# Attention scores of the second kind of head: two products of 128 rows and two of 32 rows

**Profile.** How to read it: one execution, slowest core, us unless ns; L and a number is a source line. 1 busy time by engine, 2 the same in 40 slices (tenths; PEclk the granted TensorE clock), 3 DMA queues, 4 the chain that set the end, 5 groups by cost and what they waited for, 6 DMA issues and landing times. The chain is left out here.

```text
span 2992.6 us, 56058 instructions
## 1 busy us (share of the span) xinstructions
PE 2826.5 (94%) x20084; PEld 2619.8 (88%) x20084; DVE 1820.7 (61%) x3158; ACT 1479.4 (49%) x2701; POOL 684.4 (23%) x1247
## 2 busy tenths in 40 slices
PE   8999899999999999999999999999965999999994
PEld 7888698999998888887999999988844999999994
DVE  6777767888887777676334334433345555555555
ACT  4333336888887777677223223321222445544443
POOL 0000013444443333334000000000013233332331
PEclk9999898999999999999999999999976999999997
DMA  6556592202113224443757564456655898889977
GB/s 212 158 157 191 152 377 86 71 24 72 50 33 93 75 74 108 102 125 99 225 137 228 160 203 132 144 174 197 190 138 141 198 207 199 201 203 209 207 161 260
DMA packets 529044, 461.87 MB, mean 154 GB/s; under 512 B 53458, under 2 KB 464802, under 8 KB 528880
## 3 DMA queue, kind: packets, MB, share of 16 engines
q1 hardware_dynamic: 510256, 411.74, 48.0%
q0 software_dynamic: 16256, 47.89, 7.5%
q10 hardware_dynamic: 2368, 0.16, 0.0%
HBM read 315.57 MB, written 144.14 MB: 154 GB/s over the span
## 5 line engine op out<-in xcount | busy, mean ns | idle before, releaser
L1576 DVE TENSOR_REDUCE t_peak<-t_s_ps 128x1 f32<-128x1024 f32 (+2 forms) x276 | 336.8, 1221 | 84.8 <-PE t_s_ps L1388 83.9
L1388 PE MATMUL t_s_ps<-t_k,t_q 96*128 96x512 f32 (+2 forms) x1392 | 379.0, 402 | 4.8 <-ACT t_probs L1492 4.8
L1840 PE MATMUL c_acc<-c_tokens,c_w_hi 128*128 128x260 f32 x2048 | 373.0, 283 | 4.5 <-DVE c_w_lo L1913 4.5
L1601 DVE TENSOR_TENSOR t_pt_lo<-t_tp,t_pt_hi 128x512 fp32r<-128x512 f32 x552 | 336.4, 650 | 36.1 <-ACT t_pt_hi L1522 35.5
L1522 ACT CAST t_pt_hi<-t_tp 128x512 fp32r<-128x512 f32 x552 | 284.7, 565 | 113.0 <-PE t_tp L1418 112.0
L1840 PEld LDWEIGHTS c_acc<-c_tokens,c_w_hi 128*128 128x128 f32 x2048 | 316.8, 189 | 4.8 <-issue 4.8
L1492 ACT ACTIVATE t_probs<-t_s_ps,t_bias 128x1024 f32<-128x1024 f32 (+2 forms) x276 | 308.2, 1117 | 22.8 <-POOL t_bias L1655 8.1
L2445 PE MATMUL e_gu<-e_x_hi,w_hi 128*128 128x260 f32 x1024 | 293.7, 287 | 0.9 <-DVE e_x_lo L2650 0.9
L2445 PE MATMUL e_gu<-e_x_lo,w_hi 128*128 128x260 f32 x1024 | 289.9, 283 | 0.0
L1840 PE MATMUL c_acc<-c_tokens,c_w_lo 128*128 128x260 f32 x1024 | 289.8, 283 | 0.0
L2445 PE MATMUL e_gu<-e_x_hi,w_lo 128*128 128x260 f32 x1024 | 289.6, 283 | 0.0
(11 more groups left out here) (299 smaller groups left out, 6569.2 us busy)
## 6 DMA issues: line engine op xcount, KB each, us to landing
c_raw<-in_w_in SPq DMA_DIRECT2D x64, 512.0 KB, 5.6
w_raw<-in_w_gate SPq DMA_DIRECT2D x64, 512.0 KB, 6.9
w_raw<-in_w_up SPq DMA_DIRECT2D x64, 512.0 KB, 9.3
w_raw<-in_w_down SPq DMA_DIRECT2D x64, 512.0 KB, 4.5
c_tokens<-o_t SPq DMA_DIRECT2D x32, 520.0 KB, 6.7
c_tokens<-hn_t SPq DMA_DIRECT2D x16, 1040.0 KB, 9.3
r_mt<-mix_t SPq DMA_DIRECT2D x32, 512.0 KB, 5.2
mix_t<-c_out_hi SPq DMA_DIRECT2D x32, 260.0 KB, 2.1
```

Of the source, the lines that this page charges most:

```text
L1388: ins = pe.matmul(s_ps[0:r, n % 2, half * 512:(half + 1) * 512], query(n, a), key(n, c, half * 512, (half + 1) * 512), start=(at == 0), st ...
L1576: dve.tensor_reduce(peak[0:r, b % 2, i:i + 1], s_ps[0:r, n % 2, :], AX_X, ALU.max).then_inc(peak_done, 1)
L1601: dve.tensor_tensor(pt_lo[span], tp[:, f % RING, :].rearrange("p (t n) -> p t n", t=4)[:, :, 0:r], pt_hi[span].bitcast(F32), ALU.subtract) ...
L1840: pe.matmul(acc[:, b, mixer, 0:W], w[:, parity, mixer, k, :], tokens[t % 2][:, part, k, cols], start=(k == 0 and at == 0), stop=(k == DK - ...
```

**Starting point.**

| what | before |
|---|---|
| median of the runs | 2997.29 us |
| the profiled execution's own time | 2994.37 us |
| its span, mean granted clock | 2992.6 us, 0.972 |
| TensorE (PE) busy | 2826.5 us, 94% |
| units of the second kind: 870 to 1405 us | 535 us, PE busy 527.43, VectorE 384.65, ScalarE 390.49 |
| PE waiting for `t_k` loads in that stretch | 7.5 us in all, 7 times, the longest 5.6 us |
| DMA engines busy in that stretch | 0.34, 89 GB/s |
| score products there (L1388), 512 columns over 96 rows | 768 of full chunks, 399 ns each in the mean |

**Reference program.**

```python
def attend_mla(qb):
    qn, qr = qb[..., :MLA_NOPE_DIM], qb[..., MLA_NOPE_DIM:]
    s = (jnp.einsum('bqhd,bkhd->bhqk', qn, k_nope, preferred_element_type=jnp.float32)
         + jnp.einsum('bqhd,bkd->bhqk', qr, k_rope, preferred_element_type=jnp.float32)) * scale_m
    p = jax.nn.softmax(s, axis=-1).astype(v_m.dtype)
    o = jnp.einsum('bhqk,bkhd->bqhd', p, v_m)
```

**Change tried.** The six products of a chunk (three passes, two halves of 512 keys) become two passes over 128 rows and one last pair of products over 32 rows. The queries lie in three layouts of 128, 128 and 96 rows, the keys in two of 128 rows, with 32 key rows of the second 512 keys in a further place. The last pair reads rows 32 to 63 for the first half and rows 64 to 95 for the second. The scores against the meta tokens stay two products. A unit's load becomes 26 transfers.

```diff
+    def far_keys(self, p):
+        return self.q[p][NOPE:QK_M, 3 * TOK:3 * TOK + SEQ // 2]
     def load_qk(self, sp, scr, u):
...
+            one, two, three = (q[:, i * TOK:(i + 1) * TOK] for i in range(3))
+            for stacked in (one, two):
+                put_straight(stacked[0:NOPE, :], 0, 0, nope)
+                put_rotated(stacked[rotated, :], 0)
+            put_rotated(one[extra, :], 1)
+            put_straight(two[extra, :], 1, 0, low)
+            put_straight(three[0:NOPE, :], 1, 0, nope)
+            put_straight(three[rotated, :], 1, 0, high)
             for part in range(2):
...
+                put_straight(k[0:NOPE, p, part, :], part, 1, nope)
+                sp.dma_start(k[rotated, p, part, :].bitcast(F32), scr["kr_t"][part, g, :, :]).then_inc(loaded, 16)
+            sp.dma_start(k[extra, p, 0, :].bitcast(F32), scr["kr_t"][0, g, :, :]).then_inc(loaded, 16)
+            sp.dma_start(k[extra, p, 1, 0:SEQ].bitcast(F32).rearrange("p (i n) -> p i n", n=2 * P),
+                         scr["mqk_x"][0, g, :, low, 1, h // 2, :].rearrange("i p n -> p i n")).then_inc(loaded, 16)
+            sp.dma_start(k[extra, p, 1, SEQ:TOK].bitcast(F32), self.v[NOPE:QK_M, p, XCH, 0:META].bitcast(F32)).then_inc(loaded, 16)
+            sp.dma_start(self.far_keys(p)[:, :].bitcast(F32).rearrange("p (i n) -> p i n", n=2 * P),
+                         scr["mqk_x"][0, g, DOUBLES // 2:, high, 1, h // 2, :].rearrange("i p n -> p i n")).then_inc(loaded, 16)
...
-            qk_total[u % 2] += 16 * (14 if mla else 4)
+            qk_total[u % 2] += 16 * (26 if mla else 4)
...
+            def remainder(n, lo, hi):
+                u, at, r = chunks[n]
+                return q[u % 2][lo:hi, 2 * TOK + at:2 * TOK + at + r]
             def passes(n):
-                return [(0, 0), (0, 1), (1, 0)] if units[chunks[n][0]][0] else [(0, 0), (0, 1)]
+                return [(0, 0), (1, 1)] if units[chunks[n][0]][0] else [(0, 0), (0, 1)]
...
+                if mla:
+                    pe.matmul(s_ps[0:r, n % 2, 0:512], remainder(n, ROT, NOPE), k[ROT:NOPE, p, 0, 0:512], start=False, stop=True)
+                    ins = pe.matmul(s_ps[0:r, n % 2, 512:SEQ], remainder(n, NOPE, QK_M), held.far_keys(p), start=False, stop=True)
```

More of the change, by code:

```diff
@@ L177, in load_qk @@
         if mla:
-            half = slice(h % 2 * NOPE, h % 2 * NOPE + NOPE)
-            turned = slice(h % 4 * ROT, h % 4 * ROT + ROT)
-            for part in range(2):
[L181 to L190, removed]
@@ new lines, in load_qk, with put @@
+            first = h % 2 * NOPE
+            nope, low, high = slice(first, first + NOPE), slice(first, first + ROT), slice(first + ROT, first + NOPE)
+            turned, rotated = slice(h % 4 * ROT, h % 4 * ROT + ROT), slice(NOPE, QK_M)
+            extra = slice(QK_M, P)
+            def put(tile, x, meta):
+                sp.dma_start(tile[:, 0:SEQ].bitcast(F32).rearrange("p (i n) -> p i n", n=2 * P), x.rearrange("i p n -> p i n"))\
+                    .then_inc(loaded, 16)
+                sp.dma_start(tile[:, SEQ:TOK].bitcast(F32), meta).then_inc(loaded, 16)
@@ new lines, in put_straight, with put_rotated @@
+            def put_straight(tile, part, which, rows):
+                put(tile, scr["mqk_x"][part, g, :, rows, which, h // 2, :], scr["mqk_meta"][part, rows, which, h // 2, :])
+            def put_rotated(tile, part):
+                put(tile, scr["mrot_x"][part, g, :, turned, h // 4, :], scr["mrot_meta"][part, turned, h // 4, :])
+            one, two, three = (q[:, i * TOK:(i + 1) * TOK] for i in range(3))
+            for stacked in (one, two):
+                put_straight(stacked[0:NOPE, :], 0, 0, nope)
+                put_rotated(stacked[rotated, :], 0)
@@ L1362, in query @@
                 u, at, r = chunks[n]
-                if units[u][0]:
-                    return q[u % 2][0:QK_M, part * TOK + at:part * TOK + at + r]
-                return q[u % 2][:, at:at + r]
+                return q[u % 2][:, part * TOK + at:part * TOK + at + r]
             def key(n, part, lo, hi):
                 u = chunks[n][0]
-                return k[0:QK_M if units[u][0] else P, u % 2, part, lo:hi]
+                return k[:, u % 2, part, lo:hi]
+            def remainder(n, lo, hi):
+                u, at, r = chunks[n]
+                return q[u % 2][lo:hi, 2 * TOK + at:2 * TOK + at + r]
             def passes(n):
-                return [(0, 0), (0, 1), (1, 0)] if units[chunks[n][0]][0] else [(0, 0), (0, 1)]
+                return [(0, 0), (1, 1)] if units[chunks[n][0]][0] else [(0, 0), (0, 1)]
             def loaded_before(n):
@@ L1384, in scores @@
                     pe.wait_ge(exp_done, n - 1)
-                todo = passes(n)
-                for at, (a, c) in enumerate(todo):
+                mla, p = units[chunks[n][0]][0], chunks[n][0] % 2
+                for at, (a, c) in enumerate(passes(n)):
                     for half in range(2):
@@ L1389, in scores @@
                                         key(n, c, half * 512, (half + 1) * 512),
-                                        start=(at == 0), stop=(at == len(todo) - 1))
+                                        start=(at == 0), stop=(at == 1 and not mla))
+                if mla:
+                    pe.matmul(s_ps[0:r, n % 2, 0:512], remainder(n, ROT, NOPE), k[ROT:NOPE, p, 0, 0:512], start=False, stop=True)
+                    ins = pe.matmul(s_ps[0:r, n % 2, 512:SEQ], remainder(n, NOPE, QK_M), held.far_keys(p), start=False, stop=True)
                 ins.then_inc(s_filled, 1)
@@ L1402, in meta_scores @@
                     mla = units[u][0]
-                    both = k[0:QK_M if mla else P, u % 2, :, SEQ:TOK]
+                    both = k[:, u % 2, :, SEQ:TOK]
                     out = tp[0:rows(n), f % RING, i * 2 * META:(i + 1) * 2 * META]
@@ L1406, in meta_scores @@
                     if mla:
-                        ins = pe.matmul(out[:, 0:META], query(n, 1), key(n, 0, SEQ, TOK), start=False, stop=True)
+                        ins = pe.matmul(out[:, 0:META], remainder(n, 0, NOPE), k[0:NOPE, u % 2, 0, SEQ:TOK], start=False, stop=True)
                 ins.then_inc(tp_filled, 1)
```

**Forecast.** Bound: a loop without slack, load (11.6 us) plus work up to the next load (21.7 us). Per unit 7.8 + 3 - 1.5 - 0.5 = 8.8 us, fifteen units 132, less 4 and 4: 3121 us, between 3070 and 3165.

**Effect.** Run time went up by 5.1%.

| what | before | after |
|---|---|---|
| median of the runs | 2996.65 us (4 runs) | 3149.34 us (4 runs, 3146.47 to 3154.30) |
| ratio to before, 95% interval | | 1.0512, 1.0493 to 1.0530 |
| span, mean granted clock | 2992.6 us, 0.972 | 3147.9 us, 0.952 |
| units of the second kind of head | 870 to 1405 us | 873 to 1560 us |
| TensorE waiting there for the load of a unit | 7.5 us, 7 times | 89.8 us, 15 times |

The account below looks back on a forecast made before the run.

Parts of the forecast that it names:

- The length of the load: SP queue ahead of TensorE's wait: twelve added transfers at 0.65 us each lengthen the load by 7.8 us a unit.
- products beside the wait: TensorE products on either side of the wait for a load absorb a little of it: 0.5 us less a unit.
- The clock: TensorE after each wait for a load: the granted clock falls, about 3 us of work lost a unit.
- The saving of the products: Last two 32-row products of a chunk run side by side: about 0.26 us saved a chunk, 1.5 us a unit.
- The sum: Units of the second kind of head: 8.8 us added per unit, 132 us in fifteen units.
- the prediction's figure without any overlap: Whole kernel if the two 32-row products do not run side by side: 3144 us.
- The 8 us taken off at the end: Whole kernel: 4 us less for the first and last unit together, 4 more for waits there already.
- The other side: Loads land in time and row groups overlap in 128 chunks: 33 us less, 2964 us; chance of faster 0.04.

**Why the prediction was right, and which terms were off.**

The prediction was 3121 us, between 3070 and 3165, and slower; measured were 3149.34 us, 5.1% above before.

The main cause is the one it named: the twelve transfers that the change adds are issued in one queue ahead of the transfer for which TensorE waits. In the trace after the change TensorE waits for a unit's load 15 times, 89.8 us in all, where it waited 7.5 us before. With the added transfers alone, and the products of before, the kernel took 3130.31 us, 135 us more than before. With the whole change but each load issued one store earlier in the same queue, the waits were gone and the kernel took 3015.53 us: 134 of the 153 us came back without a byte less to move. Of these 134 us 89.8 are the length of the waits. In a run in which TensorE was kept busy during the waits the kernel was 30 us faster than the change (3114.38 us; ratios 1.0412 and 1.0512), and in its trace TensorE needed 2.5 us a unit less after the waits, about 37 us in all. This is the lower clock; the kernel won less than 37 in part because the work put into the waits ran some 5 us longer than they had. For some 7 of the 134 us no cause is shown.

**The length of the load.** The prediction put the added time at 12 x 0.65 = 7.8 us a unit, less 0.5 for products beside the wait. Measured: 17.8 us from the first issue to the product that waited, in place of 11.5 in the mean, so 6.3 us; TensorE waited 6.0 us in each of fifteen units and not 7 to 8. The price of one issue was the mean of the fourteen old ones, one of which had taken 1.25 us; the twelve added ones made the issuing 6.5 us longer, and several of them, of 32 rows, took 0.43 us each.

**The clock.** The prediction took 3 us a unit, from one wait in the trace before, after which the granted clock was 0.64 and 0.68. That wait had another cause (its load was issued by 1231.35 us and the product that waited started only at 1237.17, with the DMA engines at a share of 1.14 on the way), but what followed it is what follows the waits of the change: there the clock is 0.51 in the five microseconds after a wait of 5.77 us, the lower level of 1.2 GHz, and 1.00 in the next five. With 50 transposes that nobody reads in each wait the clock stayed up (0.99 over the stretch), and the work from the end of a wait to the next load took 23.0 us in place of 25.5. So 2.5 us a unit: right in kind, a little large.

**The saving of the products: the term that was wrong.** The prediction allowed 1.5 us a unit if the two products of 32 rows ran side by side, which would be as five products in place of six. It priced a product at 0.26 us, a sixth of a duration of 1.57 us; the next product starts 1.40 us after the first of the six, so one is worth 0.23. They do run side by side by the trace (both start at 1051.01). But four products take 1.02 us and the pair another 0.42, together 1.44 us for a chunk, and the six of before take 1.40 (from 1004.26 to 1005.66). At 0.23 us for each of the four and for the pair it would be 1.17 us, so 0.27 us are lost at the two changes of rows. The weights of the pair are loaded only when the pair starts, and those of the product behind it only when that one starts: the weight load stands idle for 0.36 us ahead of the pair and for 0.25 us behind it. The Trainium skill, "TensorEngine Tiling (Array Packing)", section Tiling Modes, states that a change of the tiling mode, other than a change of the tile, drains TensorE; the trace agrees, with these two gaps. That the gaps use up what the overlap saves is read from the trace; no run changes the rows of the pair, but one changes those of the meta scores, which come next.

**The meta scores: a term that was missing.** The prediction counted two products for two and so no cost. But the second is now over 64 rows between products of 128, so rows change at each of the six products of a block, which take 1.25 us in place of 0.69. With that product over 96 rows and the load early, the kernel took 2989.05 us, 26.5 us less than with 64 rows and the load early.

Products and meta scores together cost 30 us by themselves (3025.72 us with the 14 transfers of before). In the whole change part of that lies under the waits: it takes 18 us more than the load alone (153 against 135).

**The sum.** From one load to the next 43.4 us pass in the mean, and 33.5 before: 9.9 us more a unit, where the prediction had 8.8. The load gave 6.3 of them (predicted 7.3 after the 0.5), the clock 2.5 (predicted 3), the products 1.1 more (23.0 us from a wait to the next load with the clock up, against 21.9 before; predicted were 1.5 less). So the mechanism was right in its two large terms, and the time came as near as it did partly by luck: the load and the clock were taken too high, and the cost of the products was left out. The same holds for the prediction's figure without any overlap, 3144 us. The 8 us taken off at the end, for the first and last unit and for waits already there, do not show: fifteen times 9.9 are 149 us, and measured were 153.

**The other side.** The way to 2964 us that the prediction named, with loads in time and an overlap that saves 33 us, did not open even where the loads were in time: with the load early on both sides the change is slower by 31 us (3015.53 against 2979.63 us, by the ratios to their own runs of before, 1.0061 and 0.9956).

**What to carry to other kernels.**

When a change repacks operands to save products, count the transfers it adds in the queue ahead of the wait first, and find how long before that wait the queue reaches them: here twelve added issues cost over four times what the products did, and moving the load ahead of one store took the waits away. Count as a cost each place where consecutive products use another number of rows, since here two products side by side saved nothing, with such a change before and after them (1.44 us a chunk against 1.40). A product over more rows than it needs can be the cheaper one: 96 rows in place of 64 saved 26.5 us.

**What the runs showed of the hardware.**

- A weight load was hidden under the product before it where the rows stayed the same, and where they went between 96 and 128: products of 16 and 32 columns started 0.11 us apart. Between 128 and 64 rows the starts are 0.21 us apart, each load together with its product.
- Two products of 32 rows on different rows (32 to 63, and 64 to 95) start in the same moment, and the next product, over 128 rows, starts 0.42 us later, the change of rows included. In a row of six products over 96 rows the six take 1.40 us, so one takes 0.23.
- An idle time of 5.8 us was followed by about five microseconds at the lower clock; with TensorE busy on work that nobody reads until 0.6 us before the load landed, the products after it ran at full speed, and the kernel was 30 us faster for it.
